# Position biases of the third mixer's chosen attention: added by GpSimd into the score buffers instead of by matmuls into PSUM

## The diff under test

The bias matmuls are gone, and with them the reversing matrix. The table of biases by distance is written to DRAM in 32 copies instead of one; with a row stride of one table less one element, four DMAs of 32 partitions each bring the biases in the queries' own order. For each head GpSimd adds mask and bias of the two long parts into `d_raw`, in two operations, as soon as the buffer is free (`d_exped`). VectorE then multiplies the scores by the scale and adds `d_raw`, where it added `b_sel` before; for the 16 meta rows it adds the bias in its own small operation. VectorE has a new wait, for `d_bias_put`; TensorE no longer waits for `bias_loaded`.

```diff
+COPIES = 32
 BIAS_W = TT + P + META
 BIAS_SHIFT = [P + META, P, 0]
...
+            dve.wait_ge(s.d_bias_put, 2 * (h + 1))
-            dve.scalar_tensor_tensor(raw[:, 0:K1 + K2], scores[:, 0:K1 + K2], DH ** -0.5, t.b_sel[:, :], ALU.mult, ALU.add)
-            dve.tensor_scalar(raw[0:META, K1 + K2:UC], scores[0:META, K1 + K2:UC], DH ** -0.5, None, ALU.mult).then_inc(s.d_biased, 1)
+            dve.scalar_tensor_tensor(raw[:, 0:K1 + K2], scores[:, 0:K1 + K2], DH ** -0.5, raw[:, 0:K1 + K2], ALU.mult, ALU.add)
+            dve.scalar_tensor_tensor(raw[0:META, K1 + K2:UC], scores[0:META, K1 + K2:UC], DH ** -0.5, t.d_bias[0:META, h, BIAS_SHIFT[0]:BIAS_SHIFT[0] + META],
+                                     ALU.mult, ALU.add).then_inc(s.d_biased, 1)
...
-                pe.matmul(b[0:rows, c0:c1], t.b_aq[:, h // 2, q0:q0 + rows], t.b_akz[:, h, 0:c1 - c0], start=True, stop=False)
-                sh = BIAS_SHIFT[tile]
-                ins = pe.matmul(b[0:rows, c0:c1], t.const2("flip")[:, 0:rows], t.d_bias[:, h, sh:sh + c1 - c0], start=False, stop=True)
+                ins = pe.matmul(b[0:rows, c0:c1], t.b_aq[:, h // 2, q0:q0 + rows], t.b_akz[:, h, 0:c1 - c0], start=True, stop=True)
...
-                pe.wait_ge(s.bias_loaded, 16)
...
-    pool.dma_start(by_distance_d, t.b_gb[0:DSA_H, 0:2, :].rearrange("p a n -> p (a n)")).then_inc(s.distance_written, 16)
+    dist = t.b_gb[0:DSA_H, 0:2, :].rearrange("p a n -> p (a n)")
+    pool.dma_start(by_distance_d.rearrange("c h n -> h c n"), dist[:, None, :].to_broadcast([DSA_H, COPIES, TOEP_N])).then_inc(s.distance_written, 16)
...
-    skew = bass.AP(by_distance_d.tensor, TOEP_0 - P - META - (P - 1), [[1, P], [TOEP_N, DSA_H], [1, BIAS_W]])
-    pool.dma_start(t.d_bias[:, :, :], skew).then_inc(s.bias_loaded, 16)
+    for first in range(0, P, COPIES):
+        rows = bass.AP(by_distance_d.tensor, TOEP_0 - P - META - first, [[DSA_H * TOEP_N - 1, COPIES], [TOEP_N, DSA_H], [1, BIAS_W]])
+        pool.dma_start(t.d_bias[first:first + COPIES, :, :], rows).then_inc(s.bias_loaded, 16)
+    pool.wait_ge(s.bias_loaded, 16 * P // COPIES)
+    pool.wait_ge(s.b_selected, 2)
+    for h in range(DSA_H):
+        if h >= 2:
+            pool.wait_ge(s.d_exped, h - 1)
+        raw = t.d_raw[:, h % 2, :]
+        for c0, c1, tile, rows in D_PARTS:
+            bias = t.d_bias[0:rows, h, BIAS_SHIFT[tile]:BIAS_SHIFT[tile] + c1 - c0]
+            if tile:
+                pool.tensor_tensor(raw[:, c0:c1], t.b_sel[:, c0:c1], bias, ALU.add).then_inc(s.d_bias_put, 1)
```

More of the change, by code:

```diff
@@ L388, in constants_2 @@
     c["neg_from"] = np.where(i[:, None] >= i[None, :], -1.0, 0.0)
-    c["flip"] = np.eye(P)[::-1] * DH ** 0.5
     return c
@@ L498 @@
     "lin_turned lin_scored lin_new lin_out norm_squared norm_summed norm_root norm_mean "
-    "iw_turned silu_tanh d_scored d_biased d_topped d_exped d_weighted d_turned d_copied d_weighed "
+    "iw_turned silu_tanh d_scored d_bias_put d_biased d_topped d_exped d_weighted d_turned d_copied d_weighed "
     "sum_added cd_zeroed rot_turned r_rotated heads_gated "
@@ L3247 @@
     out = nc.dram_tensor("out_t", (P, KD, SEQ), F32, kind="ExternalOutput").ap()
-    by_distance = nc.dram_tensor("by_distance_dram", (DSA_H, TOEP_N), F32, kind="Internal").ap()
+    by_distance = nc.dram_tensor("by_distance_dram", (COPIES, DSA_H, TOEP_N), F32, kind="Internal").ap()
     build(nc, *args, out, by_distance, places, places2, plan)
```

## The program it belongs to

```python
def dsa_attention(q, k, v, iq, ik, iw, rel_bias, chunk, valid, topk):
        ...
        score = jnp.where(adm[None], score, NEG_INF)
        _, idx = lax.top_k(score, topk)
        kg = take(k, idx)
        vg = take(v, idx)
        logits = jnp.einsum('bqhd,bqkhd->bhqk', qb, kg).astype(jnp.float32) * dh ** -0.5
        bias = rel_bias[rel_bucket(idx - qpos[None, :, None])]
        logits = logits + jnp.transpose(bias, (0, 3, 1, 2)).astype(jnp.float32)
        ok = valid[idx] & (chunk[idx] <= qchunk[None, :, None])
        logits = jnp.where(ok[:, None], logits, NEG_INF)
        p = jax.nn.softmax(logits, axis=-1).astype(v.dtype)
        return jnp.einsum('bhqk,bqkhd->bhqd', p, vg)
        ...
```

## Where the time went without the edit

| | |
|---|---|
| median of 3 runs | 1106.22 us (1103.87 to 1107.29) |
| the profiled execution | 1104.96 us, its span 1103.6 us |
| TensorE busy | 1063.2 us, 96% of the span |
| VectorE busy | 724.3 us, 66% |
| ScalarE busy | 540.9 us, 49% |
| GpSimd busy | 16.9 us, 2% |
| chain that ended last | TensorE 77%, VectorE 14%, ScalarE 6% of the span |

### Its profile

How to read it: one execution, slowest core, us unless ns; L and a number is a source line. 1 busy time by engine, 2 the same in 40 slices (tenths; PEclk the granted TensorE clock), 3 DMA queues, 4 the chain that set the end, 5 groups by cost and what they waited for, 6 DMA issues and landing times.

```text
span 1103.6 us, 19151 instructions
## 1 busy us (share of the span) xinstructions
PE 1063.2 (96%) x7946; PEld 989.7 (90%) x7946; DVE 724.3 (66%) x1354; ACT 540.9 (49%) x936; POOL 16.9 (2%) x30
## 2 busy tenths in 40 slices
PE   9999899999999989999999999999999999999996
PEld 9988799999999977778999999999887779897996
DVE  5798677555557789985865555588546656745563
ACT  5544555455445436663554445445424546333763
POOL 0000000000001000000000000000000001000000
PEclk9999999999999989999999999999989999999998
DMA  8543225545552441113465545424324314332211
GB/s 318 191 158 142 89 109 190 205 179 192 194 191 86 179 154 39 40 39 127 187 216 175 182 189 191 153 78 154 115 77 138 116 39 162 144 121 109 77 39 39
DMA packets 23222, 152.30 MB, mean 138 GB/s; under 512 B 2552, under 2 KB 4744, under 8 KB 5600
## 3 DMA queue, kind: packets, MB, share of 16 engines
q1 hardware_dynamic: 21488, 146.01, 36.9%
q10 hardware_dynamic: 1248, 3.35, 0.8%
q0 software_dynamic: 400, 1.72, 0.5%
HBM read 150.00 MB, written 1.07 MB: 137 GB/s over the span
## 4 chain that ended last, share of the span: by engine, by line
PE 77%; DVE 14%; ACT 6%; issue 2%; DMA 1%; ACTq 0%; DVEq 0%
PE psum L2347 72%; DVE weights_split L1328 4%; ACT weights_split L778 2%; DVE c_stat L1492 1%; DVE c_raw L1486 1%; ACT d_prob L1139 1%; PE psum L2818 1%; PE psum L2820 1%; DMA residual<-x_t_dram 1%; ACT c_prob L906 1%; DVE d_stat L2051 1%; PE psum L2846 1%; DVE c_q_parts L1725 0%; DVE c_prob L1498 0%; DMA weight_ring<-weights_dram 0%
## 5 line engine op out<-in xcount | busy, mean ns | idle before, releaser
L2347 PE MATMUL psum<-operand_high,weights_split 128*128 128x256 f32 (+1 forms) x2416 | 465.7, 288 | 4.5 <-DVE operand_low L1374 1.8
L1328 DVE TENSOR_TENSOR weights_split<-weight_ring,weights_split 128x1024 fp32r<-128x1024 f32 x273 | 331.1, 1225 | 203.5 <-ACT weights_split L778 202.3
L778 ACT CAST weights_split<-weight_ring 128x1024 fp32r<-128x1024 f32 x273 | 282.6, 1046 | 224.5 <-PE psum L2347 217.6
L2347 PEld LDWEIGHTS psum<-operand_high,weights_split 128*128 128x128 f32 x2416 | 383.1, 190 | 8.7 <-DVE operand_low L1374 2.6
L2347 PE MATMUL psum<-operand_low,weights_split 128*128 128x256 f32 (+1 forms) x1208 | 342.6, 284 | 0.0
L2347 PEld LDWEIGHTS psum<-operand_low,weights_split 128*128 128x128 f32 x1208 | 229.2, 190 | 1.3
L2347 PE MATMUL psum<-hidden_high,weights_split 128*128 128x256 f32 x1024 | 184.5, 280 | 0.0
L2347 PEld LDWEIGHTS psum<-hidden_high,weights_split 128*128 128x128 f32 x1024 | 157.8, 188 | 0.2
L2347 PE MATMUL psum<-hidden_low,weights_split 128*128 128x256 f32 x512 | 143.1, 280 | 0.0
L2347 PEld LDWEIGHTS psum<-hidden_low,weights_split 128*128 128x128 f32 x512 | 96.0, 188 | 0.2
L2347 PE MATMUL psum<-weights_split,operand_high 128*128 128x512 f32 x224 | 75.2, 418 | 0.0
(11 more groups left out here) (364 smaller groups left out, 1368.3 us busy)
## 6 DMA issues: line engine op xcount, KB each, us to landing
weight_ring<-weights_dram SPq DMA_DIRECT2D x136, 1024.0 KB, 4.8
constants<-constants_dram ACTq DMA_DIRECT2D x1, 2152.0 KB, 8.8
d_bias<-by_distance_dram POOLq DMA_DIRECT2D x1, 1664.0 KB, 7.6
weight_ring<-weights_dram SPq DMA_DIRECT2D x2, 512.0 KB, 6.5
out_t<-squares SPq DMA_DIRECT2D x2, 512.0 KB, 3.0
constants<-constants_dram SPq DMA_DIRECT2D x1, 945.0 KB, 9.7
residual<-x_t_dram ACTq DMA_DIRECT2D x3, 256.0 KB, 7.6
params<-params_dram ACTq DMA_DIRECT2D x1, 315.0 KB, 7.9
```

What stands on the lines that cost most here:

```text
L778: nc.scalar.copy(high, raw).then_inc(s.weights_rounded, 1)
L1328: nc.vector.tensor_tensor(rest, raw, high.bitcast(F32), ALU.subtract).then_inc(s.weights_split, 1)
L2347: return pe.matmul(out, lhs, rhs, start=start, stop=stop, skip_group_check=True)
```

## Expected

The heads were taken as bound by a chain of ScalarE and VectorE, with TensorE on it only at head 0 and after about 898 us. Head 0's 0.76 us saved and nothing added gave about -0.7 us: 1105.3 us, range 1100.5 to 1109.5.

## Timing with the edit

The edit hardly moved the run time (+0.36%).

The kernel after takes 1110.57 us (median of 16 runs, 1107.17 to 1113.38), beside 1105.36 us of before (16 runs, 1103.64 to 1108.86): ratio 1.0036, 95% interval 1.0022 to 1.005. Every ratio compares all runs of a kernel with the runs of before timed in the same session; it is not the quotient of two medians, and the median of before was itself 1107.46, 1107.59 and 1108.53 us in the later sessions. The change makes the kernel slower by a quarter of a per cent or so, and the first comparison lies at the upper end.

The account below looks back on a forecast made before the run.

Parts of the forecast that it names:

- VectorE's two operations keep their shapes, so nothing is added there: In the heads: VectorE's two edited operations keep their shapes, so the change adds 0 us on VectorE.
- From head 2 on this hides: GpSimd's additions, 1.2 to 2.8 us a head, hide because the buffer is free some 8 us before VectorE needs it.
- Slow each other, 1 us a head, 1114 us: Rival, heads: GpSimd's additions and VectorE's operations slow each other, 8 us in all; slower by over 0.3% had chance 0.17.
- Head 0's 0.76 us lies on the path: At head 0 TensorE is on the chain, so its six removed bias passes save 0.76 us.
- The other 5.3 us turn into longer waits: The rest of TensorE's removed bias work becomes longer waits for ScalarE and VectorE, with no gain in time.
- 6.1 us: TensorE time removed over eight heads: six bias passes per head, 0.76 us a head.

## Review

### Why the prediction was wrong

The forecast was 1105.3 us, 0.7 us faster, between 1100.5 and 1109.5; measured were 1110.57 us beside 1105.36 of before, 0.36% slower. Two later comparisons gave 0.08 and 0.26%.

**The main cause.** GpSimd's additions read two buffers in SBUF, and while they do, VectorE's operations with two inputs in SBUF are held up. VectorE is on the chain there. From VectorE's last operation on the mask, which begins the stretch of the heads, to the last head's exponentials the kernel before took 49.1 us and the kernel after 50.6, 50.8 and 51.1 us in three traces; with GpSimd writing zeros instead of reading and adding, and all else as after, it took 48.7 us in both of its traces, and the kernel 1107.35 and 1107.47 us, no more than before. So the reads cost about 2 us (1.8 to 2.3), of which the lighter TensorE gives 0.4 back; doing the additions twice cost 3.1 us more. VectorE's own operations account for 1.8 of it: 1.27 us in four of them behind the mask, and 0.17 to 0.19 us in each of the next three weight splits. In the third trace another 0.4 us came in at 883 us, where VectorE waited for a TensorE that had a granted clock of 0.88.

**"VectorE's two operations keep their shapes, so nothing is added there": the step that failed.** The prediction put the change's cost on VectorE at nothing, because the two operations that it edits keep their shapes. Those two did keep their lengths (0.59 and 0.57 us for the larger one); it was VectorE's other operations that grew. Four of them behind the last mask took 3.81 instead of 2.54 us, and the weight split that follows the exponentials of each of heads 0 to 2 took 1.40 to 1.42 instead of 1.23. Additions were priced by their own length against VectorE's need of the result, and not by what else runs meanwhile.

**"From head 2 on this hides."** The prediction let the additions vanish because the buffer is free some 8 us before VectorE needs it. As a deadline that was right: GpSimd had head 2's sums at 856.9 us, VectorE began to use them at 864.1. At head 0 too: the sums were never waited for, and the biases had landed before the mask was ready.

**"Slow each other, 1 us a head, 1114 us."** This was the prediction's strongest rival: that the two engines slow each other. Its mechanism was the true one, and its size was too large: 2 us in all. It costs only where the additions fall on an operation with two SBUF inputs, which from head 3's exponentials on they no longer did: from then on ScalarE makes a rounded copy of 0.40 us ahead of its part of the weights, and the split begins when the additions are over. The hint was in the row of GpSimd's earlier additions (728 to 1717 ns for one shape), and the timeline of the kernel before shows the cost itself, in the first mixer:

```profile
91.23 1.75 DVE L1328 TENSOR_TENSOR weights_split<-weight_ring,weights_split 128x1024 fp32r<-128x1024 f32 x1
```

```profile
91.00 2.58 POOL L3182 TENSOR_TENSOR a_y<-a_y,branch_out 128x256 f32<-128x256 f32 x2 [89.71 <-DVE a_y L1602]
115.01 1.60 POOL L3182 TENSOR_TENSOR a_y<-a_y,branch_out 128x256 f32<-128x256 f32 x2 [21.42 <-DVE a_y L1602]
```

Beside the first pair a weight split of VectorE took 1.75 us instead of 1.22, and the pair itself 2.58 us; beside the second pair, which took 1.60 us, VectorE mostly read PSUM or a single buffer. The rival had a chance of 0.17 for "slower by over 0.3%", and of the three comparisons only the first lies there.

**"Head 0's 0.76 us lies on the path."** The prediction took the length of head 0's bias matmuls on the chain as the gain. Right in kind, too large. With the bias matmuls left out of the kernel before, the stretch was 0.40 us shorter, and only 0.25 of that came at head 0. VectorE had waited for them only 0.17 us; until then it was busy with a weight split and a gate. The length of the removed piece of the chain isn't the gain: the engine behind it could start only a little sooner.

**"The other 5.3 us turn into longer waits."** Right as to the time: leaving the bias matmuls out moved the kernel by -0.07% (-0.26 to +0.12%), and TensorE's longest wait for ScalarE's copy went from 1.6 to 3.8 us. Only part turned into waits, though: TensorE's idle time over the heads grew from 2.9 to 6.3 us, while its mean granted clock there fell from 0.97 to 0.93. And the added idle time together with the later VectorE may have had a price that was not thought of. In two of three traces of the kernel after, TensorE's granted clock fell to the lower level (1.2 of 2.4 GHz) right behind that wait, at about 902 us, where TensorE alone is on the chain, and what takes 15.9 us otherwise took 17.4 and 18.9. It was so as well with the additions done twice (18.9), and in none of the six traces in which either GpSimd read nothing or TensorE had its old work. Three of four traces against none of six make this likely, and don't prove it. The times don't decide it either: with TensorE's work put back the kernel took 1109.75 us, and the kernel after in the same session 1107.64. And before's own longest runs (up to 1112 us, at a granted clock of 0.978 to 0.981) were never traced, so a fall at this place may come without the change too. The Trainium skill, in TensorE: Matmul & The Clock Gate, section "What's actually happening", says that the clock follows how busy TensorE has been. The traces agree so far as longest waits of 3.3 to 4.0 us stood ahead of the falls, but waits of 3.8 to 3.9 us stood as well in three traces without a fall there.

**The measured size.** Together that is, on average of three traces, 1.7 us in the heads and 1.5 us behind them. By their medians the first comparison showed 5.2 us, two more 0.2 and 2.0 us. Part of the 5.2 is which runs of before it met: none of those 16 took over 1108.9 us, while in the three later sessions 9 of 35, 4 of 17 and 6 of 23 runs of before took 1110 us or more. The first pair of traces differs by another 2.4 us ahead of the heads. The new transfers don't make it (before with them alone: 1107.61 us, 1.0001), and it comes and goes: the last mask stood at 845.4, 847.4 and 848.1 us in three traces of the same kernel, with another granted clock ahead of it (0.73, 0.66 and 0.86 in 395 to 420 us, 0.94, 1.00 and 0.97 in 740 to 800 us, for the traces at 848.1, 845.4 and 847.4). Why the first comparison shows more than the two costs was not settled beyond that.

### What to carry to other kernels

Before moving work to an idle GpSimd, list what VectorE does in those microseconds. If GpSimd reads SBUF while VectorE runs operations with two inputs from SBUF, the addition is paid for on VectorE, even when its result is early; here it was free beside operations that read PSUM or a single buffer, and while VectorE was waiting anyway. And work taken off an engine that waits later anyway gains little: here 0.40 of 6.1 us, where VectorE had waited for it 0.17 us.

### What the runs showed of the hardware

- The hold-up goes both ways. Additions of GpSimd that take 1.21 us a pair took 3.70 us for two pairs (2.4 when undisturbed) when a weight split of 1.23 us and two further operations with two SBUF inputs ran beside them; VectorE's 0.43 and 0.44 us became 0.73 and 0.89 us.
- VectorE's operations with at most one input in SBUF were spared: wholly inside GpSimd's additions, two with an input in PSUM took 0.43 and 0.58 us and three row maxima 0.71 us, as in the kernel before.
- GpSimd writing into the same buffers for 1.59 us per head lengthened nothing (splits of 1218 to 1227 ns, operations of 0.44 us left at 0.44).
- One and the same program reached the same instruction at 845.4 to 848.1 us from run to run. TensorE's granted clock ahead of it differed as well, but its mean up to the instruction was 0.98 in all three traces, so that the clock alone sets the difference is not shown. A difference of 2 us between two traces is therefore to be read between marks close to the change, where it repeated to 0.01 us as long as GpSimd read nothing (48.71, 48.72 and 48.72 without the bias matmuls, 49.11 and 49.12 with them) and to 0.5 us when it did.
